# One place per ring slot for the split weights of a two-block transformer kernel

## What was changed

Each slot keeps one place, whichever operand its piece is. Before, a moving piece was shifted by 64 bytes, forwards in slots 0 and 2 and backwards in slots 1 and 3. Distances of a piece from the tokens, in bytes mod 512:

| slot | moving, before | still, before | both, after |
|---|---|---|---|
| 0 | 0 | 448 | 448 |
| 1 | 0 | 64 | 64 |
| 2 | 256 | 192 | 192 |
| 3 | 256 | 320 | 320 |

```diff
-MOVING_AT = tuple(s * (PIECE + 2 * LINE) + (LINE, -LINE)[s % 2] for s in range(SPLIT_RING))
-STILL_AT = tuple(s * (PIECE + 2 * LINE) for s in range(SPLIT_RING))
+PLACE_AT = tuple(s * (PIECE + 2 * LINE) for s in range(SPLIT_RING))
...
-        def place(n, low):
-
-            name, _, _, _, kind = pieces[n]
-            if name[:2] == "fi":
-                still = int(name[2:]) >= 2
-            else:
-                still = kind == "cols"
-            return (STILL_AT if still else MOVING_AT)[home[n]]
+        def place(n):
+            return PLACE_AT[home[n]]
```

More of the change, by code:

```diff
@@ L391, in two_blocks_kernel @@
         outside_low = [AH[:, 2 * k:2 * k + 2, :].rearrange("p b s -> p (b s)") for k in range(4)]
-        def place(n, low):
-            name, _, _, _, kind = pieces[n]
-            if name[:2] == "fi":
-                still = int(name[2:]) >= 2
-            else:
-                still = kind == "cols"
-            return (STILL_AT if still else MOVING_AT)[home[n]]
+        def place(n):
+            return PLACE_AT[home[n]]
         def part(n, low, w=slice(0, None)):
-            at = place(n, low)
+            at = place(n)
             first, last, _ = w.indices(pieces[n][2] * pieces[n][3])
@@ L413, in both_halves @@
         def both_halves(name):
-            first = place(index[(name, 0)], 0)
-            pitch = place(index[(name, 1)], 0) - first
+            first = place(index[(name, 0)])
+            pitch = place(index[(name, 1)]) - first
             start = min(first, SPLIT_SIZE - 2 * pitch)
```

## The program it belongs to

```python
proj = jnp.einsum('bsd,de->bse', h, w_in)          # even and odd mixer
y    = jnp.einsum('bse,ed->bsd', o, w_out)
...
proj = u @ w_in[l]                                 # second block
x = x + merged @ w_o[l]
hf = rms_norm_2(x, ffn_norm_g[l]) @ w_ffn_in[l]
gt, up = jnp.split(hf, 2, axis=-1)
x = x + (jax.nn.silu(gt) * up) @ w_ffn_out[l]
```

## Where the time went without the edit

| | before |
|---|---|
| median of 3 runs | 740.45 us (740.44 to 743.48) |
| the profiled execution, its time | 742.2 us |
| the profiled execution, its span | 740.4 us |
| TensorE matmuls, busy | 723.4 us (98%) |
| VectorE, busy | 513.6 us (69%) |
| ScalarE, busy | 379.9 us (51%) |
| VectorE's subtraction into WL, 103 of them | 233.5 us, mean 2,278 ns |
| ScalarE's copy into WH, 103 of them | 196.0 us, mean 1,909 ns |
| TensorE's mean granted clock, share of full speed | 0.998 |

### Its profile

One profiled execution on the slowest core, in us unless ns is written; L12 is line 12 of the kernel. 1 busy time (PEld: TensorE's weight loads), 2 busy tenths in 40 slices (PEclk: granted clock), 3 DMA queues, 4 the chain that ended last, 5 costly groups with the idle time before them and its releaser, 6 DMA issues.

```text
span 740.4 us, 12159 instructions
## 1 busy us (share of the span) xinstructions
PE 723.4 (98%) x4991; PEld 623.9 (84%) x4991; DVE 513.6 (69%) x707; ACT 379.9 (51%) x577; POOL 27.8 (4%) x44
## 2 busy tenths in 40 slices
PE   5999999999999999999999999999999999999998
PEld 2687886568888878688989999999988999999886
DVE  2486769647797898885879999847964655546431
ACT  2565567636443766455544355598543644444330
POOL 3000000100000000022000000000000000000000
PEclk9999999999999999999999999999999999999999
DMA  9994546933667333443756545523454654455611
GB/s 367 422 390 163 207 171 243 418 165 135 234 222 290 114 114 122 164 169 126 266 190 205 191 173 185 214 86 114 171 186 155 227 228 155 188 227 178 220 57 58
DMA packets 21958, 146.50 MB, mean 198 GB/s; under 512 B 2588, under 2 KB 2716, under 8 KB 5392
## 3 DMA queue, kind: packets, MB, share of 16 engines
q1 hardware_dynamic: 20880, 142.62, 51.6%
q0 software_dynamic: 752, 2.06, 0.8%
q10 hardware_dynamic: 272, 1.05, 0.4%
HBM read 144.68 MB, written 1.05 MB: 197 GB/s over the span
## 4 chain that ended last, share of the span: by engine, by line
PE 54%; DVE 4%; issue 1%; ACT 1%
PE banks L494 17%; PE banks L495 17%; PE banks L496 17%; DVE QT L2233 2%; DVE WL L1737 1%; PE banks L588 1%; PE banks L968 0%; PE banks L953 0%; DVE KT L2260 0%; PE banks L983 0%; ACT WH L1220 0%; PE banks L972 0%; PE banks L970 0%; PE banks L958 0%; ACT L1667 0%
## 5 line engine op out<-in xcount | busy, mean ns | idle before, releaser
L1737 DVE TENSOR_TENSOR WL<-RAW,WH 128x2048 fp32r<-128x2048 f32 (+1 forms) x103 | 233.5, 2278 | 47.3 <-ACT WH L1220 47.1
L1220 ACT ACTIVATE WH<-RAW 128x2048 fp32r<-128x2048 f32 (+1 forms) x103 | 196.0, 1909 | 69.6 <-PE banks L496 60.9
L494 PE MATMUL banks<-HBOTH,WH 128*128 128x256 f32 x768 | 213.7, 278 | 0.5 <-DVE KT L2268 0.5
L496 PE MATMUL banks<-HBOTH,WL 128*128 128x256 f32 x768 | 212.8, 277 | 0.0
L495 PE MATMUL banks<-HBOTH,WH 128*128 128x256 f32 x768 | 212.7, 277 | 0.0
L494 PEld LDWEIGHTS banks<-HBOTH,WH 128*128 128x128 f32 x768 | 144.3, 188 | 1.8 <-issue 1.7
L495 PEld LDWEIGHTS banks<-HBOTH,WH 128*128 128x128 f32 x768 | 144.2, 188 | 0.1
L496 PEld LDWEIGHTS banks<-HBOTH,WL 128*128 128x128 f32 x768 | 144.2, 188 | 0.0
L494 PE MATMUL banks<-WH,HBOTH 128*128 128x512 f32 (+1 forms) x320 | 128.0, 400 | 1.8 <-DVE HBOTH L1969 0.9
L496 PE MATMUL banks<-WH,HBOTH 128*128 128x512 f32 (+1 forms) x320 | 124.7, 390 | 0.0
L495 PE MATMUL banks<-WL,HBOTH 128*128 128x512 f32 (+1 forms) x320 | 124.6, 389 | 0.0
(11 more groups left out here) (296 smaller groups left out, 911.3 us busy)
## 6 DMA issues: line engine op xcount, KB each, us to landing
RAW<-in_weights_dram SPq DMA_DIRECT2D x114, 1024.0 KB, 4.9
BIG<-in_weights_dram SPq DMA_DIRECT2D x6, 1024.0 KB, 6.9
ROTS<-in_weights_dram SPq DMA_DIRECT2D x4, 1024.0 KB, 7.5
PROBS<-in_weights_dram SPq DMA_DIRECT2D x2, 1024.0 KB, 12.5
RAW<-in_weights_dram SPq DMA_DIRECT2D x2, 816.0 KB, 11.1
GATE<-in_weights_dram SPq DMA_DIRECT2D x3, 512.0 KB, 9.9
X<-in_x_dram ACTq DMA_DIRECT2D x1, 1024.0 KB, 5.6
QT<-in_weights_dram SPq DMA_DIRECT2D x1, 1024.0 KB, 13.5
```

The lines of the kernel that those rows point to most:

```text
L494: pe.matmul(out_, lhsT=w[0], rhs=x[0], start=start, stop=False, **more)
L496: return pe.matmul(out_, lhsT=w[1], rhs=x[0], start=False, stop=stop, **more)
L1220: do(act.activation(part(n, 0), RAW[:, slot[n] % RAW_RING, 0:kb * width], ACT.Copy), high_done)
L1737: do(dve.tensor_tensor(part(n, 1), RAW[:, slot[n] % RAW_RING, w], part(n, 0), ALU.subtract), low_done)
```

## Forecast, written ahead of the run

The prediction took TensorE to bound the kernel, busy for 723.4 of 740.4 us. Its sum, 1,224 moving matmuls x 0, left 741 us as likeliest, a hair above the 740.45 of before, with a range of 739 to 749 us.

## Timing with the edit

The edit cost 0.57% of the run time.

The changed kernel takes 746.38 us (median of 17 runs, 744.52 to 749.90) beside 742.5 us for the kernel before (17 runs, 740.44 to 744.66; the first three of those gave the 740.45 us above). The ratio is 1.0057, with a 95% interval of 1.0044 to 1.0070: slower, by about 4.2 us (the two medians differ by 3.9). The granted clock is not the cause: executions with a mean granted clock of 1.000 took 740.36 and 740.65 us before (among the 23 runs taken beside the experiments) and 744.52 and 744.65 us after.

A forecast was written before the change was run, and what follows sets the result against it.

The forecast's parts named there:

- likeliest case: Whole kernel: no change in the matmuls' pace, 741 us; within 0.5% of before had chance 0.60.
- TensorE bounds the kernel, nothing is added or removed: Whole kernel: TensorE busy 723.4 of 740.4 us; the change adds or removes no instruction, byte or wait.
- The sum of 1,224 x 0: Matmuls with moving split weights: 1,224 of 512 columns, each keeping 0.443 ns a column at the new places, so no added time.
- The rival: Moving-weight matmuls: distance matters only when weights move; 4.5 ns each, 5.5 us, 746 us; over 0.5% slower had 0.35.
- other price: Moving-weight matmuls: slower by 4% of their 277 us instead of 4.5 ns each, so the kernel ends at 751.5 us.
- The case of over 0.5% slower: Whole kernel: time more than 0.5% above the kernel before, chance 0.35.

## Afterwards

### Why the prediction was right in its range and wrong in its likeliest case

**The main cause.** The change made the moving weights stand at a distance from the still operand at which TensorE streams 512 columns more slowly: 229.0 ns a matmul in slots 1 and 3 and 232.9 in slots 0 and 2, where it had been 226.7 in all four. Over the last 3,820 matmuls of the program those with moving weights took 3.34 us more and all the others together 0.15 us less, in a kernel that became 0.57% slower (1.0044 to 1.0070, about 4.2 us). That the distance to the still operand decides, and not the weights' own address, was shown by moving the other operand: with the hidden activations 64 bytes lower and the weights untouched, slot 0 fell from 5.58 to 5.46 us a piece (24 matmuls) in the one product that loads those activations, and kept its 2.79 us for 12 matmuls in a product that loads the tokens.

**TensorE bounds the kernel, nothing is added or removed: right.** VectorE's and ScalarE's busy times stayed at 513.6 to 513.8 and 379.9 us; matmuls with still weights did not change in sum (277.63 and 277.60 us).

**The sum of 1,224 x 0: wrong, and this is the step that failed.** I argued that still weights already lay at the four new distances and ran at 0.443 ns a column, and that TensorE would read the same pair of distances at the same rate with the roles exchanged. It does not. Settled paces of this study's kernels, in ns a matmul (of 512 columns, or of 256 with still weights):

| weights past the other operand, bytes mod 512 | weights move, 512 columns | weights still, 256 columns |
|---|---|---|
| 0, 256 | 226.7 | 120.0 |
| 64, 320 | 228.9 | 113.3 or 117.8 |
| 128, 384 | 233.3 | 118.7 |
| 192, 448 | 233.3 | 113.3 or 117.8 |

Still weights want an odd multiple of 64, moving weights a multiple of 256. No place is good for both. The two roles also stream different numbers of columns, and no run here separates the role from that number. With the tokens 64 bytes earlier, and so all weights at multiples of 128, the kernel took 754.17 us, 1.6% over before, of which 10.7 us stood in the still products. The trace of before held moving weights at 0 and 256 alone and still ones at odd multiples of 64 alone. Two good cells of this table had equal rates, and I read from them that all cells were good; no row of before showed moving weights at an odd multiple of 64.

**The rival's price: nearly right, its evidence wrong.** I priced the slower case at 4.5 ns a moving matmul, 5.5 us, 746 us. The settled extra is 2.2 and 6.7 ns, on average near 4.4, and the median came to 746.38 us. But the 4.5 ns came from a piece of still weights at 117.8 ns a matmul that I took for the only one, and for the matrix za's in slot 0. It was the matrix z1_0's second piece, in slot 2; 12 of the 48 pieces of still weights that meet the tokens ran at 117.8 ns before the change, at places where the others ran at 113.3; and in the trace of after that piece ran at 113.3 in the same place. The two figures agree by chance.

The measured loss is a little under 1,224 x 4.4 = 5.4 us (48 of the 1,224 stream 408 columns, not 512). In the last product, one unbroken stream, a moving matmul lost 4.4 ns (1.15 us over 264); against the tokens it lost 3.2 (2.19 us over 696). A likely reason, which was argued and not run by itself: matmuls just behind another kind of product are slower than 226.7 ns before the change too (the first five of the last product took 229 to 235 ns each), and there is less to lose there.

**Chances and range.** The likeliest case, 741 us and no change, had 0.60. The case of over 0.5% slower had 0.35 and came, by 0.57%; the interval of 0.44% to 0.70% reaches below that border. The range, 739 to 749 us, held because its upper part was set by the rival at 746 us; its other price, 751.5 us (4% of the moving matmuls' time), lay above the range.

**What the ports would say.** The Trainium skill, "SBUF — State Buffer", section "Who interferes with whom", gives TensorE two read ports, one for the moving operand and one for the weight load, and calls them independent. The runs here show that the two reads do affect each other by where they lie: one slot, at 5.46 or 5.58 us a piece, by the address of the operand that is loaded beside it. The measurement decides. How the memory makes them meet (which lines or banks) is not shown by any run here and stays open.

### What to carry to other kernels

Where TensorE is busy 98% of the time and loads a new still operand for every matmul, the distance between the two operands, mod 256 bytes, is worth a look: here 64 bytes of shift made the kernel 0.6% slower in the moving role alone, and 1.6% slower where still weights came to lie at multiples of 128 too. Measure each role by itself, by the distance between starts in the timeline and not by a matmul's duration. Give all slots that serve one role the same good distance: where good and bad alternate, the first matmuls at the good one are still slow (nine of them behind a piece at 320, three behind one at 384).

### What the runs showed of the hardware that was not expected

- A good distance pays in full only after a run of matmuls: behind a piece at a distance of 320, a piece at a distance of 0 needed 230 ns a matmul for its first 12 and 226.7 for its last 12. Behind a piece at 384, three matmuls were slow.
- Still weights at an odd multiple of 64 have two paces, 113.3 and 117.8 ns for 256 columns. A piece keeps one or the other for most of its 48 matmuls, and the same piece, in the same slot, can have either in two kernels of this study (z1_0's second: 117.8 before, 113.3 after). What decides stays open.
- The granted clock differs from one execution to the next of one kernel: over the 17 runs of the kernel after, its mean went from 0.995 (747.21 to 749.90 us) to 1.000 (744.52 and 744.65 us). It can fall with TensorE busy all through. One stretch of the windows view, in the run with moving weights at multiples of 128 and in the kernel after (window: us, then busy time and count of TensorE, weight loads, VectorE, ScalarE and GpSimd, granted clock, DMA share, GB/s):

```profile
155.00:167.00 12.00, 12.00 (x81) 9.08 (x81) 4.91 (x14) 4.90 (x14) 0.00 (x0) 1.00 0.03 13
```

```profile
155.00:167.00 12.00, 12.00 (x75) 8.88 (x74) 4.02 (x11) 3.88 (x14) 0.00 (x0) 0.86 0.07 26
```

  The mean of 0.86 in the second mixes the two levels, 2.4 and 1.2 GHz; TensorE was busy for all 12 us in both. 0.14 x 12 is 1.7 us of full clock, so two single executions can differ by that much through the clock alone. The comparisons above therefore use ratios of several runs, and stretches in which the clock is 1.00.
